# Strassen's seven products for eight of 22 contraction pairs of the feed-forward output projections

## The edit

Two units (256 rows of the contraction) form a pair. For eight pairs of each output group the 2x2 block product is done with seven products of blocks instead of eight (Strassen's method in Winograd's form). The pairs that do so stand at places 4, 6, ..., 18 of the first group and 2, 4, ..., 16 of the second; the other pairs stay plain.

- The sums of token blocks (`s_*`) are made while the hidden activations are made. The sums of weight blocks (`t_*`) are made per pair by VectorE (`t_add`), rounded by ScalarE (`t_high`), and their low parts are made by VectorE (`t_low`).
- Four products gather in the other set of accumulators and are joined into the residual by VectorE after the last Strassen pair (`combine_products`, `combine_residual`). For this the residual is kept in HBM and comes back in two halves.
- GpSimd makes the low part of the second unit of each plain pair between the Strassen pairs.
- The turning of the first group's result for the next norm in block 1 moves from VectorE to sixteen transposes on TensorE.

```diff
+    PLACES = (range(4, 20, 2), range(2, 18, 2))
...
+    turned_out = {f: [UNIT0[f"ffn{f}_out{c}"] + 2 * p + 1 for c in range(2) for p in range(2, PLACES[c][-1]) if p not in PLACES[c]] for f in (1, 2)}
+    pool_units = [*range(UNIT0["ffn1_in0"] + 7, UNIT0["ffn1_in0"] + 15, 2), *turned_out[1],
...
         @block.scalar
-            def hi_units(unit0, k0, k1):
+            def hi_units(unit0, k0, k1, width=GW):
                 for k in range(k0, k1):
                     u = unit0 + k
                     act.wait_ge(raw_loaded[u % RAW], 16 * (u // RAW + 1))
                     if u >= RING:
                         act.wait_ge(unit_used, u - RING + 1)
-                    nc.scalar.activation(w_hi[:, u % RING, :], raw[:, u % RAW, :], ACT.Copy).then_inc(hi_ready, 1)
+                    nc.scalar.activation(w_hi[:, u % RING, 0:width], raw[:, u % RAW, 0:width],
+                                         ACT.Copy).then_inc(hi_ready, 1)
                     n = u + RAW - RING
                     if n >= RAW and n % 2 == 1 and n < len(UNIT):
                         load_unit(act, n)
...
+            def t_high(n):
+                act.wait_ge(t_summed, n + 1)
+                nc.scalar.activation(t_hi[:, n % 2, :, :], t_sum[:, n % 2, :, :], ACT.Copy).then_inc(t_rounded, 1)
+
+            def hi_pair(f, c, p):
+                u0 = UNIT0[f"ffn{f}_out{c}"]
+                hi_units(u0, 2 * p, 2 * p + 1, BLK if p in PLACES[c] else GW)
+                hi_units(u0, 2 * p + 1, 2 * p + 2)
+                if p + 1 in PLACES[c]:
+                    t_high((2 * (f - 1) + c) * SEVENS + PLACES[c].index(p + 1))
...
         @block.vector
+            def t_add(n):
+                a = seven_unit(n)
+                b = a + 1
+                dve.wait_ge(raw_loaded[a % RAW], 16 * (a // RAW + 1))
+                dve.wait_ge(raw_loaded[b % RAW], 16 * (b // RAW + 1))
...
+                chain(nc.vector.tensor_tensor(t1, b11, b12, ALU.add))
+                nc.vector.tensor_tensor(t3, b12, b22, ALU.add)
+                chain(nc.vector.tensor_tensor(t2, t1, b22, ALU.add))
+                nc.vector.tensor_tensor(t4, t2, b21, ALU.add).then_inc(t_summed, 1)
+
+            def t_low(n):
+                dve.wait_ge(t_rounded, n + 1)
+                nc.vector.tensor_tensor(t_lo[:, n % 2, :, :], t_sum[:, n % 2, :, :], t_hi[:, n % 2, :, :].bitcast(F32),
+                                        ALU.subtract).then_inc(t_split, 1)
+
+            def lo_pair(f, c, p, between=None):
+                u0 = UNIT0[f"ffn{f}_out{c}"]
+                n = (2 * (f - 1) + c) * SEVENS
+                if p + 1 in PLACES[c]:
+                    t_add(n + PLACES[c].index(p + 1))
+                if p in PLACES[c]:
+                    a = u0 + 2 * p
+                    t_low(n + PLACES[c].index(p))
+                    dve.wait_ge(hi_ready, a + 1)
+                    nc.vector.tensor_tensor(w_lo[:, a % RAW, 0:BLK], raw[:, a % RAW, 0:BLK],
+                                            w_hi[:, a % RING, 0:BLK].bitcast(F32), ALU.subtract).then_inc(lo_ready, 1)
+                else:
+                    lo_units(u0, 2 * p, 2 * p + 1)
+                if between is not None:
+                    between()
+                lo_units(u0, 2 * p + 1, 2 * p + 2)
...
         @block.tensor
+            def seven(f, c, p):
...
+                pe.wait_ge(hi_ready, a + 2)
+                high_passes(p1, x11, w11, first)
+                high_passes(c11, x12, w21, False)
+                high_passes(c12, x_s4, w22, False)
+                pe.wait_ge(t_rounded, n + 1)
+                high_passes(q2, x_s2, w_t2, first)
+                high_passes(q3, x_s3, w_t3, first)
+                high_passes(q1, x_s1, w_t1, first)
+                high_passes(c21, x22, w_t4, False)
+                pe.wait_ge(t_split, n + 1)
+                low_pass(q2, x_s2, w_t2, last)
+                low_pass(q3, x_s3, w_t3, last)
+                low_pass(q1, x_s1, w_t1, last)
+                low_pass(c21, x22, w_t4, False)
+                pe.wait_ge(lo_ready, LOW[a])
+                low_pass(p1, x11, w11, last)
+                pe.wait_ge(lo_ready, LOW[a + 1])
+                low_pass(c11, x12, w21, False)
+                low_pass(c12, x_s4, w22, False).then_inc(unit_used, 2)
...
             def ffn_out(f):
                 pe.wait_ge(taken, TAKEN[last])
-                group(a, hidT_hi, hidT_lo, 0, KF - 4)
+                pairs(f, 0, 0, PLACES[0][0])
+                pe.wait_ge(s_split, 2 * SEVENS * f)
+                pe.wait_ge(staged, STAGED[last] + TOK)
+                pairs(f, 0, PLACES[0][0], KF // 2 - 2)
...
                 if f == 1:
-                    group(b, hidT_hi, hidT_lo, 0, KF)
+                    pairs(f, 1, PLACES[1][0], KF // 2 - 2)
+                    pe.wait_ge(combined, m + 8 + 5)
+                    turn(from_half(stage, 0), SET[a], HALF)
+                    pairs(f, 1, KF // 2 - 2, KF // 2)
```

More of the change, by code:

```diff
@@ L72, in build, with seven_unit @@
     SET = {name: i % 2 for i, (name, _) in enumerate(groups)}
+    CHUNKS = (3, 4, 5, 6, 7, 0, 1, 2)
+    SEVENS = len(CHUNKS)
+    PLACES = (range(4, 20, 2), range(2, 18, 2))
+    FROM_H = 5
+    PAIRS = []
+    for places in PLACES:
+        seven = iter(4 * i for i in CHUNKS)
+        plain = iter([*(4 * i + 2 for i in range(SEVENS)), *range(4 * SEVENS, KF, 2)])
+        PAIRS.append([next(seven) if p in places else next(plain) for p in range(KF // 2)])
+    K_OUT = [[k + j for k in order for j in range(2)] for order in PAIRS]
+    T1, T2, T3, T4 = range(4)
+    S2, S3, S4 = range(3)
+    def seven_unit(n):
+        c = n // SEVENS % 2
+        return UNIT0[f"ffn{1 + n // (2 * SEVENS)}_out{c}"] + 2 * PLACES[c][n % SEVENS]
     def done(group):
         return UNIT0[group] + UNITS[group]
-    pool_units = [*range(UNIT0["ffn1_in0"] + 7, UNIT0["ffn1_in0"] + 15, 2), *range(UNIT0["mix_out0"] + 5, done("mix_out0"), 2),
+    turned_out = {f: [UNIT0[f"ffn{f}_out{c}"] + 2 * p + 1 for c in range(2) for p in range(2, PLACES[c][-1]) if p not in PLACES[c]] for f in (1, 2)}
+    pool_units = [*range(UNIT0["ffn1_in0"] + 7, UNIT0["ffn1_in0"] + 15, 2), *turned_out[1],
+                  *range(UNIT0["mix_out0"] + 5, done("mix_out0"), 2),
                   *range(UNIT0["mix_out1"] + 1, done("mix_out1"), 2), *range(UNIT0["q0"] + 5, UNIT0["q0"] + 13, 2),
-                  *(UNIT0[name] + k for name in ("k1", "v0") for k in (5, 7, 8, 10, 12, 14))]
+                  *(UNIT0[name] + k for name in ("k1", "v0") for k in (5, 7, 8, 10, 12, 14)), *turned_out[2]]
     LOW = {}
@@ L86, in build @@
     f2 = [(f"ffn2_in{g}", 2) for g in range(FG)]
-    TURN = starts([("x0", 4), ("x1", 4)] + f1 + [("ffn1_out0", 4), ("ffn1_out1", 4), ("H", 4), ("B", 4),
+    TURN = starts([("x0", 4), ("x1", 4)] + f1[:-1] + [("ffn1_out0", 4), ("ffn1_out1", 4), ("H", 4), ("B", 4),
                   ("U", 4), ("mix_out0", 4), ("mix_out1", 4), ("q0", 4), ("q1", 4),
@@ L159, in build @@
     big = extra + 8 * KB
+    SLOT = P * 4 * 3
+    s_at = [extra + i * SLOT for i in range(5)] + [big + 2 * KF * KB] + [BASE + i * SLOT for i in range(10)]
+    s_hi = [put(f"s_hi{i}", [P, 3, P], F32R, at=s_at[2 * i]) for i in range(SEVENS)]
+    s_lo = [put(f"s_lo{i}", [P, 3, P], F32R, at=s_at[2 * i + 1]) for i in range(SEVENS)]
+    s_sum = [put(f"s_sum{i}", [P, 3, P], F32, at=s_at[2 * i + 1]) for i in range(SEVENS)]
+    t_hi = put("t_hi", [P, 2, 4, BLK], F32R, at=BASE + 16 * KB)
+    t_lo = put("t_lo", [P, 2, 4, BLK], F32R, at=BASE + 32 * KB)
+    t_sum = put("t_sum", [P, 2, 4, BLK], F32, at=BASE + 32 * KB)
     hidT_hi = put("hidT_hi", [P, KF, SEQ], F32R, at=big)
     hidT_lo = put("hidT_lo", [P, KF, SEQ], F32R, at=big + KF * KB)
+    hid_sum = put("hid_sum", [P, KF, SEQ], F32, at=big + KF * KB)
+    last_hid = put("last_hid", [P, 4, SEQ], F32, at=at_scratch)
     yT_hi = put("yT_hi", [P, KD, SEQ], F32R, at=big)
@@ L227, in build @@
         gfin_loaded = sem("gfin_loaded")
+        t_summed = sem("t_summed")
+        t_rounded = sem("t_rounded")
+        t_split = sem("t_split")
+        corner_copied = sem("corner_copied")
+        s_summed = sem("s_summed")
+        s_rounded = sem("s_rounded")
+        s_split = sem("s_split")
+        last_turned = sem("last_turned")
+        product_copied = sem("product_copied")
+        combined = sem("combined")
+        h_kept = sem("h_kept")
+        stage_loaded = sem("stage_loaded")
+        half_back = sem("half_back")
+        half_moved = sem("half_moved")
         ident_zero = sem("ident_zero")
@@ L285, in build @@
         SRC = dict(sources())
-        UNIT = [(name, k) for name, n in groups for k in range(n)]
+        UNIT = [(name, K_OUT[int(name[-1])][k] if name in ("ffn1_out0", "ffn1_out1", "ffn2_out0", "ffn2_out1") else k)
+                for name, n in groups for k in range(n)]
         def load_unit(engine, u):
@@ L324, in _, with residuals @@
                 load_unit(sp, u)
-            load_even(RAW, UNIT0["V"])
```

(203 more changed lines are left out.)

77 lines of the change are left out of this document (46 added, 31 removed).

## The program it belongs to

```python
def _swiglu(x, w_in, w_out):
    gate, up = jnp.split(x @ w_in, 2, axis=-1)
    return (jax.nn.silu(gate) * up) @ w_out

h = h + 0.5 * _swiglu(_rmsnorm(h, g_ffn1[l]), w_ffn1_in[l], w_ffn1_out[l])
...
h = h + 0.5 * _swiglu(_rmsnorm(h, g_ffn2[l]), w_ffn2_in[l], w_ffn2_out[l])
return _rmsnorm(h, g_final)
```

## Baseline

| | before |
|---|---|
| median of 3 runs | 2136.78 us (2136.11 to 2136.96) |
| profiled execution: its span | 2134.1 us |
| mean granted TensorE clock | 0.999 |
| TensorE products busy | 2123.1 us, 99%, 9477 instructions |
| VectorE busy | 1459.8 us, 68% |
| ScalarE busy | 964.6 us, 45% |
| GpSimd busy | 89.9 us, 4% |
| HBM traffic | 193 GB/s over the span |
| chain of waits: share of TensorE | 99% |

### Profiler output for the unedited kernel

The page is one execution under the profiler, slowest core; times in us unless marked ns, Lnnn a source line. Parts: engine busy times, 40 slices in busy tenths (PEclk is TensorE's granted clock), DMA queues, the critical chain, the costliest instruction groups (busy, mean ns, idle before and its releaser), DMA issues.

```text
span 2134.1 us, 23529 instructions
## 1 busy us (share of the span) xinstructions
PE 2123.1 (99%) x9477; PEld 1762.4 (83%) x9477; DVE 1459.8 (68%) x1755; ACT 964.6 (45%) x1090; POOL 89.9 (4%) x42
## 2 busy tenths in 40 slices
PE   9999999999999999999999999999999999999998
PEld 7888888888888888888888888888888888888887
DVE  6776667666474677898888884687776667664544
ACT  6444444444344444444554444445444444443433
POOL 2000000000000000004300220000000000000000
PEclk9999999999999999999999999999999999999999
DMA  7666666665556666755556554566666666655564
GB/s 257 208 195 191 195 192 194 196 193 192 195 189 196 186 201 204 221 183 192 191 190 198 166 177 159 188 206 199 196 192 193 195 190 196 193 194 194 193 193 147
DMA packets 160401, 412.65 MB, mean 193 GB/s; under 512 B 12716, under 2 KB 14628, under 8 KB 160164
## 3 DMA queue, kind: packets, MB, share of 16 engines
q1 hardware_dynamic: 81728, 210.00, 31.7%
q10 hardware_dynamic: 78564, 201.15, 31.0%
HBM read 409.01 MB, written 2.10 MB: 193 GB/s over the span
## 4 chain that ended last, share of the span: by engine, by line
PE 99%; ACT 0%; DMA 0%; DVE 0%; SPq 0%; issue 0%; ACTq 0%; DVEq 0%
PE ps L1196 97%; PE ps L1223 1%; DMA raw<-in_w_ffn_in 0%; PE ps L1364 0%; DVE h L1125 0%; ACT scratch L657 0%; PE ps L1210 0%; SPq L310 0%; DVE ms_part L1140 0%; ACT w_hi L379 0%; DVE xT_lo L710 0%; ACT xT_hi L390 0%; ACT h L679 0%; SPq L295 0%; ACT h L681 0%
## 5 line engine op out<-in xcount | busy, mean ns | idle before, releaser
L702 DVE TENSOR_TENSOR w_lo<-raw,w_hi 128x1024 fp32r<-128x1024 f32 x734 | 908.4, 1246 | 564.9 <-ACT w_hi L379 558.1
L379 ACT ACTIVATE w_hi<-raw 128x1024 fp32r<-128x1024 f32 x767 | 806.0, 1061 | 979.9 <-PE ps L1196 908.5
L1196 PE MATMUL ps<-w_hi,xT_hi 128*128 128x512 f32 x1848 | 494.5, 389 | 0.1
L1196 PE MATMUL ps<-w_hi,xT_lo 128*128 128x512 f32 x1848 | 493.9, 389 | 0.0
L1196 PE MATMUL ps<-w_lo,xT_hi 128*128 128x512 f32 x1848 | 493.9, 389 | 0.0
L1196 PEld LDWEIGHTS ps<-w_hi,xT_lo 128*128 128x128 f32 x1848 | 347.0, 188 | 72.1
L1196 PEld LDWEIGHTS ps<-w_lo,xT_hi 128*128 128x128 f32 x1848 | 347.0, 188 | 71.9
L1196 PEld LDWEIGHTS ps<-w_hi,xT_hi 128*128 128x128 f32 x1848 | 346.7, 188 | 72.2 <-DVE xT_lo L710 0.5
L762 DVE STREAM_TRANSPOSE ps<-stage 32x256 f32<-32x256 f32 (+1 forms) x464 | 241.5, 520 | 8.6
L1196 PE MATMUL ps<-w_hi,hidT_hi 128*128 128x512 f32 x700 | 188.5, 389 | 0.0
L1196 PE MATMUL ps<-w_hi,hidT_lo 128*128 128x512 f32 x700 | 188.5, 389 | 0.0
(11 more groups left out here) (144 smaller groups left out, 909.6 us busy)
## 6 DMA issues: line engine op xcount, KB each, us to landing
raw<-in_w_ffn_in SPq DMA_DIRECT2D x178, 512.0 KB, 4.7
raw<-in_w_ffn_in ACTq DMA_DIRECT2D x173, 512.0 KB, 4.6
raw<-in_w_ffn_out SPq DMA_DIRECT2D x88, 512.0 KB, 4.5
raw<-in_w_ffn_out ACTq DMA_DIRECT2D x88, 512.0 KB, 4.5
raw<-in_w_mix_in SPq DMA_DIRECT2D x40, 512.0 KB, 4.0
raw<-in_w_mix_in ACTq DMA_DIRECT2D x40, 512.0 KB, 4.1
raw<-in_w_mix_out SPq DMA_DIRECT2D x16, 512.0 KB, 4.6
raw<-in_w_mix_out ACTq DMA_DIRECT2D x16, 512.0 KB, 4.5
```

Source lines behind the costliest of these rows:

```text
L379: nc.scalar.activation(w_hi[:, u % RING, :], raw[:, u % RAW, :], ACT.Copy).then_inc(hi_ready, 1)
L702: nc.vector.tensor_tensor(w_lo[:, u % RAW, :], raw[:, u % RAW, :], w_hi[:, u % RING, :].bitcast(F32), ALU.subtract).then_inc(lo_ready, 1)
L1196: ins = nc.tensor.matmul(bank(s, t * GW + b * BLK, BLK), xs[:, k, t * P:(t + 1) * P], ws_[:, (unit0 + k) % (RING if ws_ is w_hi else RAW), ...
```

## Measured

New time over old: 1.0197, so slower.

The changed kernel takes 2179.14 us (2174.31 to 2182.02, 4 runs) against 2136.45 us before on the same chip: ratio 1.0197, 95% interval 1.0183 to 1.0212. It is 42.7 us slower.

The account below looks back on a forecast made before the run. TensorE was taken to bound the kernel where the change acts, but to lose time to a ring of load landings: 2136.8 - 21.8 saved + 2 for transposes + 106 lost = 2223 us, range 2178 to 2268.

Parts of the forecast that it names:

- the mechanism: Output groups: ScalarE waits for a load and VectorE's sums before issuing the next odd load; 14.0 us against 10.2 of TensorE work.
- the size of the loss per turn: Output groups: TensorE loses 3.8 us per Strassen pair with its plain pair.
- the number of turns: Output groups: buffers cover about one turn per group, leaving 7 x 4 = 28 losing turns, 106 us.
- VectorE's own 8.3 us a turn: Output groups: VectorE is busy some 8.3 of 10.2 us per Strassen pair and following plain pair, so its work fits.
- the saving: Output groups: eight Strassen pairs in each of four groups drop 96 TensorE products, 21.8 us.
- The sixteen transposes: New transposes on TensorE: cost about 2 us, at a product's pace at most 3.6 us.
- the length of the ring: Output groups: two landings of 4.2, sums 2.8, roundings 2.0 and 0.6, semaphores 0.2: 14.0 us.
- The named way to the faster side: Output-group loads land in about 2.3 us, ring closes inside 10.2 us, 2117 us; chance 0.10 of faster by over 0.2%.

## Looking back

### Why the prediction was wrong in size and right in direction

It forecast 2223 us, 86.5 us over the kernel before, with a range of 2178 to 2268; measured were 2179.14 us as the median, 42.7 us over. The direction and the mechanism hold, the size of the loss per turn and the number of turns do not. (A turn is one Strassen pair with one plain pair, 45 products; a landing is the time from the issue of a load to its arrival.)

**Main cause.** The kernel got slower because the change joined the odd loads into a ring that is longer than TensorE's work. ScalarE issues a load when it dispatches the rounding of the odd unit before, and now it first has to wait for VectorE's four sums of weight blocks, which need the load just issued: landing, landing, sums, 11.65 us for a turn read in the trace (others 10.9 to 13.2) against 10.2 us of products. With nothing changed but that SyncE issues these loads as soon as a buffer is free, the time fell from 2179.1 to 2143.4 us; the same edit in the kernel before the change left it at 2136.4. That is 35.7 us of a loss of about 62.6 us (42.7 measured + 21.8 of products saved - 1.9 for the transposes). With GpSimd's low parts of the output projections given back to VectorE, both with and without it, the same edit was worth 44.0 us (2170.4 to 2126.5).

**The second cause, not forecast.** Of the rest, GpSimd's low parts hold VectorE out: a sum of 0.69 us takes 2.80 us beside one. With ScalarE's loads still in their ring this is mostly hidden, because VectorE waits for the load anyway (giving GpSimd's low parts back to VectorE, and nothing else, gained 8.7 us). With the loads issued by SyncE, VectorE's turn was 10.87 us because of it, and giving GpSimd's low parts back as well brought 2126.5 us, another 17.0 us less and 9.7 us below the kernel before. The forecast had counted VectorE's own 8.3 us a turn and left out what GpSimd takes from it.

**Right: the saving.** 96 products at 0.227 us, 21.8 us; consecutive products into one accumulator keep the pace, 0.23 us in the Strassen pairs too. The sixteen transposes were busy for 1.9 us (2 forecast).

**The step that failed: the length of the ring.** It was put at 14.0 us: two landings of 4.2, sums 2.8, ScalarE's rounding of the sums 2.0 and of half a unit 0.6, "and only then" the next load, and 0.2 for semaphores. The landings (4.42 and 4.27 us) and the sums (2.74 us) were right. The two roundings are not in the ring: the load left 0.18 us after the rounding of the sums began. Without these 2.6 us the same sum is 11.4 us, near the 11.65 read. The loss per turn is then about 1.5 us where the forecast had 3.8; measured over four turns (TensorE's waits at 519.14 to 568.97 us) the mean turn was 12.5 us, 2.3 over.

**Also too large: 28 turns of loss.** TensorE waited in 20, together 42.9 us, where 28 x 3.8 = 106 was forecast. After the wait at 568.97 us a whole turn passed without one: that turn of the ring took 10.87 us (from one rounding of the sums to the next), while TensorE's products were slowed by the clock.

**Missing: the clock.** Behind a wait of 2.44 us the granted clock was 0.57 over 4 us, near the lower of its two levels; such falls came behind 8 of TensorE's 20 waits. Which waits bring one is open: one of 1.90 us did, one of 2.70 us did not. Over the execution the clock was 0.992 instead of 0.999, an estimated 15 us. Waits of 42.9, the clock's 15 and the 1.9 of the transposes, less 21.8, give 38 of the 44.3 us by which the span grew; 6 us are not assigned.

**Luck in the number.** That the median lies inside the range at all, at its lower end, is not the merit of the sum. With the ring at 11.4 us the same sum gives 28 x 1.2 = 34 us of loss and 2151 us, 28 us below what was measured: the two roundings that did not belong in it stood in for the clock and for turns longer than 11.4 us, which the sum did not have.

**The named way to the faster side** was landings of 2.3 us that let the ring close in time. Loads landed no faster (median 4.5 us as before), so it did not come. The faster side was there, but by another way: the loads issued elsewhere and GpSimd kept quiet.

Left open: why single turns of the ring vary from 10.9 to 13.2 us, and the last 10 us between 2126.5 and the bare sum of 2116.5 (2136.4 - 21.8 + 1.9), of which 6.2 are four waits of TensorE for low parts.

### What to carry to other kernels

When a new step makes an engine wait for a load, look at which loads that same engine issues behind the wait: busy shares of 47% and 73% said nothing about a ring of two landings and a join that was longer than the work it fed. In adding up such a ring, count only what an instruction must wait for; an issue may overtake activations that stand before it. Work handed to GpSimd is not free for VectorE: here, once the loads were out of the ring, 1.2 us of work moved away cost 2.1 us of standing still.

### What the runs showed of the hardware

- A load issue on ScalarE's queue left 0.18 us after a 1.91 us activation had begun, ahead of two further roundings that stand before it in the program.
- GpSimd beside VectorE: one 128x512 sum of two SBUF operands went from 0.69 to 2.80 us, two 128x1024 low parts together from 2.35 to 4.55 us. VectorE lost 2.1 to 2.2 us to a GpSimd operation of 2.9 us. With the loads from SyncE the sum ended about 0.55 us after GpSimd's operation whether it began early in it (558.54, 0.61 us after GpSimd's start: 2.80 us long, ended at 561.34 against 560.80) or late (680.33, 2.02 us after it: 1.39 us long, ended at 681.72 against 681.18). In the same run, VectorE operations with an operand in PSUM took 0.47 to 0.48 us beside a GpSimd operation (at 1030 us), as they do in the kernel before.
- A wait of TensorE of 2.44 us was followed by a stretch of 4 us with a granted clock of 0.57, one of 2.70 us by a stretch with 1.00.
